# Spreading the conditioning broadcasts over the projections, and moving LayerNorm's affine steps, in a two-layer trunk

### What does this kernel compute?

```python
# DEPTH 2, SEQ 256, D_MODEL 1024, everything float32
c_act = silu(c)
for layer in range(DEPTH):
    mod = c_act @ cond_w[layer] + cond_b[layer]          # (1, 6 * 1024): the conditioning
    sh_m, sc_m, g_m, sh_f, sc_f, g_f = split(mod, 6)
    h = x * (1 + sc_m) + sh_m
    y = even_mixer(h, ...) if layer == 0 else retention_mixer(h, ...)
    x = layer_norm(ALPHA * x + g_m * y, ln_w[layer, 0], ln_b[layer, 0])
    h = x * (1 + sc_f) + sh_f
    y = swiglu(h, ...) if layer == 0 else moe_swiglu(h, ...)   # 2816 wide; 8 experts of 3584, top 2
    x = layer_norm(ALPHA * x + g_f * y, ln_w[layer, 1], ln_b[layer, 1])
# even_mixer: one projection, then a chunked gated delta rule and a windowed attention, then ev_out
# retention_mixer: per head q/k, v and gate projections (od_*), retention, head norm, then od_out
```

### What does the change do?

The broadcasts of the blocks `MIX_COND` and `END_COND` are issued elsewhere: four in levels 3 and 4, one after each of ten `ffn_up` units, two within `ffn_down`, two in the retention heads. Three row steps leave the setup (one ahead of the l2 matmuls, two within the l2 rows) and stand at levels 1, 2 and 4, and the batches are cut at the layers' border. VectorE's affine steps of the first two stages stand at the end of the stage, with weight splits between them, instead of in the following projections. In the last stage GpSimd does the affine step of tile 0, under a new semaphore, and VectorE that of tile 1.

```diff
-COND_BATCHES = (tuple((0, u) for u in FIRST_COND), tuple((0, u) for u in range(4, N_COND)) + tuple((1, u) for u in range(3)),
-                tuple((1, u) for u in range(3, N_COND)))
+COND_BATCHES = (tuple((0, u) for u in FIRST_COND), tuple((0, u) for u in range(4, N_COND)),
+                tuple((1, u) for u in range(N_COND)))
...
-LEVEL_COND = {2: (4, 5)}
-MIX_COND = (6, 7, 8, 9)
-END_COND = (((0, 10), (0, 11), (1, 0), (1, 1), (1, 2), (1, 3)), tuple((1, u) for u in range(4, 10)), ((1, 10), (1, 11)))
+LEVEL_COND = {2: (4, 5), 3: (6, 7), 4: (8, 9)}
+UP_COND = {0: (0, 10), 1: (0, 11), 2: (1, 0), 3: (1, 1), 4: (1, 2), 5: (1, 3), 6: (1, 4), 7: (1, 5), 8: (1, 6), 9: (1, 7)}
+DOWN_COND = {0: (1, 8), 2: (1, 9)}
+OD_COND = {0: 10, 1: 11}
...
# TensorE
             project(("ev_in", 3), 0)
-            cond_rows(2)
+            cond_rows()
...
             for i in range(4):
-                if i == 2:
-                    cond_rows(2)
                 pe.wait_ge(S["l2_diag"], i // 2 + 1)
...
                 if l == 1:
                     attention_scores()
+                    cond_rows()
...
-                if l % 2:
-                    cond_rows()
+                cond_rows()
                 for u in LEVEL_COND.get(l, ()):
                     cond(0, u)
...
-            for u in MIX_COND:
-                cond(0, u)
             project(("ev_out", 0), 1)
             project(("ev_out", 1), 1, steps=LAST)
-            for key in END_COND[0]:
-                cond(*key)
             turn(2, h_ready(1), BY_TILE[:2])
...
+                if u - 1 in UP_COND:
+                    cond(*UP_COND[u - 1])
                 if u:
                     ffn_turn(u - 1)
...
+                if i > 1 and i - 2 in DOWN_COND:
+                    cond(*DOWN_COND[i - 2])
                 taken(pe, "ffn_T", min(2 * i + 1, FFN // 256 - 1))
...
-            for key in END_COND[1]:
-                cond(*key)
             turn(3, h_ready(2), BY_TILE[:2])
...
+                if h - 1 in OD_COND:
+                    cond(1, OD_COND[h - 1])
                 if h:
                     weighted_values(h - 1)
...
-            for key in END_COND[2]:
-                cond(*key)
             turn(4, h_ready(3), BY_TILE)
...
# ScalarE takes the broadcasts at the same places; in normalise:
-                    keys = END_COND[stage] if stage < 3 and t == 0 else ()
-                    for key in keys[:1]:
-                        cond(*key)
                     act.wait_ge(S["norm_in"], NT * stage + t + 1)
...
-                    for key in keys[1:]:
-                        cond(*key)
...
                 split_ahead("od_g", h)
-                act.wait_ge(S["ln_done"], 2 * NT)
...
# VectorE, stage_end
-                if not part_left:
-                    affines(stage)
-
-            def affines(stage, tiles=range(NT)):
-
-                for t in tiles:
+                for t in range(NT):
+                    if part_left:
+                        split_to(part_left + 3 + t)
                     affine(stage, t)
-                dve.wait_ge(S["ln_done"], NT * stage + tiles[-1] + 1)
+                dve.wait_ge(S["ln_done"], NT * stage + NT)
...
-                if 1 <= u <= NT:
-                    affines(0, (u - 1,))
...
-                if h == 0:
-                    affines(1, (0,))
                 split_ahead("od_g", h)
-                if h == 0:
-                    affines(1, (1,))
...
             to_normalise(3, 1)
-            affine(3, 0)
             affine(3, 1)
...
# GpSimd, at its end
+            pool.wait_ge(S["ln_in"], 32 * 4)
+            pool.wait_ge(S["normed"], 3 * NT + 1)
+            G.then(tt(xs[:, 0], xs[:, 0], ln[:, 0], ALU.mult))
+            tt(xs[:, 0], xs[:, 0], ln[:, 1], ALU.add).then_inc(S["first_done"], 1)
```

More of the change, by code:

```diff
@@ L183, in pe_order @@
     o += [("go", t) for t in range(NT)] + [("cond_rows", 2)]
-    o += [("hT", 1, i) for i in (2, 3, 0, 1)] + [("cond", 0, u) for u in MIX_COND]
+    o += [("hT", 1, i) for i in (2, 3, 0, 1)]
     o += [("ev_out", u, t) for u in range(2) for t in range(NT)]
-    o += [("cond", *key) for key in END_COND[0]] + [("hT", 2, i) for i in BY_TILE[:2]]
+    o += [("hT", 2, i) for i in BY_TILE[:2]]
     for u in range(FFN // 256):
-        o += [("ffn_up", u, t) for t in range(NT)] + ([] if u else [("hT", 2, i) for i in BY_TILE[2:]])
+        o += [("ffn_up", u, t) for t in range(NT)] + ([] if u else [("hT", 2, i) for i in BY_TILE[2:]]) + ([("cond", *UP_COND[u - 1])] if u - 1 in UP_COND else [])
         o += [("ffn_T", u - 1)] if u else []
     o += [("ffn_down", t, h) for t in range(NT) for h in range(2)] + [("ffn_T", FFN // 256 - 1)]
-    o += [("cond", *key) for key in END_COND[1]] + [("hT", 3, i) for i in BY_TILE[:2]]
+    o += [("cond", *key) for key in DOWN_COND.values()]
+    o += [("hT", 3, i) for i in BY_TILE[:2]]
     for h in range(RH):
@@ L194, in pe_order @@
         if h:
+            o += [("cond", 1, OD_COND[h - 1])] if h - 1 in OD_COND else []
             o += [("ret_y", h - 1, t) for t in range(NT)]
@@ L201, in pe_order @@
     o += [("ret_y", RH - 1, t) for t in range(NT)] + [("ret_yT", RH - 1, t) for t in range(NT)]
-    o += [("cond", *key) for key in END_COND[2]] + [("hT", 4, i) for i in BY_TILE]
+    o += [("hT", 4, i) for i in BY_TILE]
     o += [("routerT",), ("router",), ("rank",)]
@@ L265 @@
     "turn_hi rows_hi nw_hi nw_lo piece_used act_hi tok_hi picked_in0 picked_in1 out_done "
-    "weighed_by scaled weighed base_ready hot_made hot_turned hot_taken result_gated back_full back_free "
+    "weighed_by scaled weighed base_ready hot_made hot_turned hot_taken result_gated back_full back_free first_done "
     "dve_step last_step over_step pool_step"
@@ L712, in _ @@
             for t in range(NT):
-                sp.wait_ge(S["ln_done"], 3 * NT + t + 1)
+                sp.wait_ge(S["ln_done" if t else "first_done"], 3 * NT + 1 if t else 1)
                 sp.dma_start(out[0, t * P:(t + 1) * P, :], xs[:, t]).then_inc(S["out_done"], 16)
@@ L1283, in cond @@
                 if l == 1:
-                    if u < 4:
-                        act.wait_ge(S["h_ready"], 4)
-                    elif u < 10:
+                    if u < 10:
                         act.wait_ge(S["h_ready"], 8)
```

### Where does the old version spend its time?

The page is one execution under the profiler, slowest core; times in us unless marked ns, Lnnn a source line. Parts: engine busy times, 40 slices in busy tenths (PEclk is TensorE's granted clock), DMA queues, the critical chain, the costliest instruction groups (busy, mean ns, idle before and its releaser), DMA issues.

```text
span 1710.9 us, 20084 instructions
## 1 busy us (share of the span) xinstructions
PE 1612.3 (94%) x7810; PEld 1291.3 (75%) x7810; DVE 1285.5 (75%) x1162; ACT 1008.8 (59%) x867; POOL 136.7 (8%) x92
## 2 busy tenths in 40 slices
PE   4987999999999999789999999999999999999996
PEld 1863766788867777578888888888888888888875
DVE  1383738655467665789898898898898888998987
ACT  1442225444344445357777777777777777777775
POOL 0420402020001001110000000000000000000004
PEclk9898999999999999889999999999999999999998
DMA  9459785965454444479999999999999999999994
GB/s 328 139 178 376 259 295 197 316 206 191 172 172 158 155 159 161 156 266 389 387 387 386 369 386 385 373 390 370 384 390 370 385 387 371 386 384 364 390 376 156
DMA packets 234370, 515.33 MB, mean 301 GB/s; under 512 B 8936, under 2 KB 40960, under 8 KB 234176
## 3 DMA queue, kind: packets, MB, share of 16 engines
q1 hardware_dynamic: 228272, 491.99, 78.6%
q0 software_dynamic: 3008, 10.20, 2.0%
q10 hardware_dynamic: 2992, 11.79, 1.9%
HBM read 507.15 MB, written 13.11 MB: 304 GB/s over the span
## 4 chain that ended last, share of the span: by engine, by line
PE 86%; DVE 7%; DMA 3%; issue 2%; ACT 2%; POOL 1%; POOLq 0%; SPq 0%; DVEq 0%
PE bank L759 25%; PE bank L761 25%; PE bank L760 25%; DMA ring<-in_cond_w 3%; PE bank L738 2%; PE bank L926 2%; PE bank L1190 1%; PE bank L754 1%; DVE arena L1793 1%; ACT w_part L1317 0%; DVE w_part L1652 0%; PE bank L1172 0%; DVE w_lo L1663 0%; PE bank L1181 0%; PE bank L771 0%
## 5 line engine op out<-in xcount | busy, mean ns | idle before, releaser
L1663 DVE TENSOR_TENSOR w_lo<-ring,w_hi 128x2048 fp32r<-128x2048 f32 x336 | 764.9, 2290 | 104.0 <-ACT w_hi L1546 102.4
L1546 ACT ACTIVATE w_hi<-ring 128x2048 fp32r<-128x2048 f32 x334 | 640.5, 1918 | 194.8 <-PE bank L761 190.4
L759 PE MATMUL bank<-w_lo,heT_hi 128*128 128x512 f32 x896 | 353.7, 395 | 3.8 <-DVE w_lo L1663 2.3
L761 PE MATMUL bank<-w_hi,heT_hi 128*128 128x512 f32 x896 | 349.7, 390 | 0.0
L760 PE MATMUL bank<-w_hi,heT_lo 128*128 128x512 f32 x896 | 348.9, 389 | 0.0
L1652 DVE TENSOR_TENSOR w_part<-ring,w_part 128x1024 fp32r<-128x1024 f32 x148 | 184.5, 1255 | 181.2 <-ACT w_part L1317 174.3
L1317 ACT ACTIVATE w_part<-ring 128x1024 fp32r<-128x1024 f32 (+1 forms) x162 | 168.9, 1049 | 233.5 <-PE bank L761 227.6
L759 PEld LDWEIGHTS bank<-w_lo,heT_hi 128*128 128x128 f32 x896 | 168.3, 188 | 39.0 <-issue 5.9
L761 PEld LDWEIGHTS bank<-w_hi,heT_hi 128*128 128x128 f32 x896 | 168.2, 188 | 35.9
L759 PE MATMUL bank<-w_part,hT_hi 128*128 128x512 f32 (+1 forms) x448 | 178.1, 398 | 17.8 <-DVE w_part L1652 12.3
L760 PEld LDWEIGHTS bank<-w_hi,heT_lo 128*128 128x128 f32 x896 | 168.4, 188 | 33.6
(11 more groups left out here) (342 smaller groups left out, 1586.3 us busy)
## 6 DMA issues: line engine op xcount, KB each, us to landing
ring<-in_moe_w_up SPq DMA_DIRECT2D x224, 1024.0 KB, 8.7
ring<-in_moe_w_down SPq DMA_DIRECT2D x112, 1024.0 KB, 7.8
ring<-in_cond_w SPq DMA_DIRECT2D x24, 2048.0 KB, 10.6
ring<-in_ffn_w_up SPq DMA_DIRECT2D x22, 1024.0 KB, 8.4
ring<-in_od_w_in SPq DMA_DIRECT2D x8, 2048.0 KB, 8.0
ring<-in_ev_w_in SPq DMA_DIRECT2D x5, 2048.0 KB, 12.5
ring<-in_ffn_w_down SPq DMA_DIRECT2D x5, 2048.0 KB, 7.6
ring<-in_od_w_in SPq DMA_DIRECT2D x8, 1024.0 KB, 7.9
```

The lines of the kernel that those rows point to most:

```text
L759: mm(bank, lhs[0], rhs[1], start=start, stop=False)
L761: return mm(bank, lhs[0], rhs[0], start=False, stop=stop)
L1546: f(w_hi[:, n % 3], half_landed(act, it, u, half), ACT.Copy) \
L1663: tt(w_lo[:, buf], at, w_hi[:, buf].bitcast(F32), ALU.subtract).then_inc(S["w_lo"], 1)
```

### How fast was the old version?

| | before |
|---|---|
| time, median of 3 runs | 1714.77 us (1712.77 to 1717.66) |
| profiled execution: time | 1712.77 us |
| profiled execution: span | 1710.9 us |
| granted TensorE clock, mean | 0.979 |
| TensorE matmul busy | 1612.3 us (94%) |
| VectorE busy | 1285.5 us (75%) |
| ScalarE busy | 1008.8 us (59%) |
| GpSimd busy | 136.7 us (8%) |
| chain that ended last | PE 86%, DVE 7%, DMA 3%, issue 2%, ACT 2%, POOL 1% |

### What was expected?

It took cond_w stops in the setup and a TensorE always busy in the levels and ffn_up as the bounds. Terms -11 + 5.5 + 3.4 - 2.5 - 2 + 8.6 + 2.7 + 5 - 1 gave about +9 us: 1724 us, 1713 to 1734.

### Did it help?

Change in run time: +1.4%.

The changed kernel takes 1739.2 us (median of 4 runs, 1739.0 to 1739.76) against 1715.57 us before (median of 4): 23.6 us more, a ratio of 1.0139 (95% interval 1.0121 to 1.0157). It is slower, as forecast, but by more than twice the 9 us of the sum, and outside the range of 1713 to 1734 us.

A forecast was written before the change was run, and what follows sets the result against it.

The forecast's parts named there:

- Ten broadcasts in ffn_up and four in ffn_down and the heads: On an always busy TensorE, ten in ffn_up add 8.6 us at 0.86 each; four in ffn_down and odd projections about 2.7.
- the six at the second stage end: Second stage end: the chain ran on VectorE there, so the six broadcasts standing there were free.
- Four broadcasts and three row steps in the levels: Levels, TensorE busy 48.00 of 48 us: row steps add 5.5 us at 1.85 each, the four cond broadcasts 3.4 us.
- 11 us saved in the setup: Delta-rule setup: row steps moved behind or out, so the second cond_w stop mostly leaves the path; 11 of 19.75 us saved.
- the forecast's terms (11 saved, 5.5 paid): Row steps leaving the setup save 11 us of cond_w stops there and cost 5.5 us in the levels.
- 2.5 us ahead of ev_out: Ahead of ev_out: removing four broadcasts, 3.43 us on the chain, gives back about 2.5 us; transposed tiles then set the start.
- 2 us at the first stage end: First stage end: six broadcasts, 5.15 us on the chain, stood partly in VectorE's normalisation; removing them saves 2 us.
- The affine steps: Back at the stage ends, 4.9 us per stage, they delay weight splits; half reaches TensorE, +5 us over two stages.
- The last tile on GpSimd: Final tile's affine step on GpSimd: saves about 1 us.

### Why the forecast had the direction and missed the size

The forecast was 1724 us, about 9 us more than before; measured were 1739.2 us, 23.6 us more.

**The main cause of the loss: broadcasts taken out of waits, where they were free and kept TensorE's clock up, and put into stretches where TensorE never waits.** Putting the eighteen moved broadcasts alone back took the changed kernel from 1739.2 to 1721.5 us, 17.7 of the 23.6 us. Sixteen of them (four in the levels, ten in ffn_up, two in ffn_down) now stand where TensorE has no pause, at 0.86 us each, 13.8 us; the two in the retention heads cost nothing, as the distances between the q/k transposes of heads 0, 1 and 2 did not change (39.96 and 40.76 us before, 39.93 and 40.77 after). The remaining 4 us are about what adding useless matmuls at the old places gave back, 3.5 us.

- **Ten broadcasts in ffn_up and four in ffn_down and the heads: right, a little high.** Forecast 8.6 and 2.7 us. The chain shows 0.86 us for each in ffn_up, where nine of them added 7.60 us; the two in ffn_down added 1.81 us and the two in the heads nothing. That the six at the second stage end had been free was right too.
- **Four broadcasts and three row steps in the levels: right.** Forecast 3.4 + 5.5 = 8.9 us, measured 9.37 us between the same points of the two chains.
- **The step that failed most: 11 us saved in the setup, of which 5.87 came.** The forecast took two cond_w transfers in the chain of waits, 9.26 and 10.49 us long, as stops of TensorE, and counted on 11 of these 19.75 us when three row steps leave the setup. The transfers were that long, but TensorE's pauses were not. It ran other matmuls while they lasted and stood for 3.00 and 1.87 us at their ends, as its timeline shows (start us, us, operation, in brackets the idle time before it and what ended it), first before and then after:

```profile
...
132.60 3.49 PE L738 MATMUL bank<-ring,mod 128*32 128x512 f32 x16 [3.00 <-DMA ring<-in_cond_w]
...
154.28 1.92 PE L738 MATMUL bank<-ring,mod 128*32 128x512 f32 x16 [1.87 <-DMA ring<-in_cond_w]
...
```

```profile
...
137.30 6.15 PE L858 MATMUL bank<-cst,arena 128*128 128x1 f32 x32 [3.56 <-ACT arena L1371]
...
```

All of TensorE's pauses between the first row step and the first level come to 10.66 us before (3.00 + 1.87 + 4.32 + 0.46 + 1.01) and 9.84 us after (3.56 + 4.80 + 0.46 + 1.02). So what the setup lost is mostly the work of the three row steps, and the levels got that work, 5.5 us. The pauses hardly shrank because another wait stood behind the first transfer: ScalarE's squares, which the l2 product needs, ended 18.4 us after the first row step in both kernels (133.10 - 114.67, 137.25 - 118.82), and the l2 product had started 21.4 us after it before. So the l2 product could start only 2.9 us earlier; TensorE idled 3.56 us ahead of it, and it took 6.15 us where it had taken 4.10. The stretch from the levels to the transposes ahead of ev_out got 1.58 us shorter, for a reason that stays open: it is 32.6 us in all four traced kernels with the three row steps in the levels and 34.2 us in both with them in the setup. In all, moving the row steps back alone gave 1741.2 us, 2 us more and within the spread, where the forecast's terms (11 saved, 5.5 paid) make it 5.5 us.

- **Two gains that were no gains: 2.5 us ahead of ev_out and 2 us at the first stage end.** The forecast expected them from taking the broadcasts away there. The chain had listed these because TensorE was busy with them last, but the wait that they stood in had another end. ev_out starts 4.24 us behind its transposes with and without them, when the weight split is done; ffn_up starts 10.50 us behind tile 0's last residual with and without the six. A chain that goes through an engine's filler work says that the filler ended last, not that the stretch would be shorter without it.
- **A cost that the forecast did not have: the clock.** Before, the granted clock was 1.00 from 260 to 320 us, with broadcasts in both waits. In the changed kernel TensorE idled 5.19 us ahead of the first stage end's transposes, and the clock was 0.92 in ev_out, 0.84 at the stage end and 0.78 at the start of ffn_up; matmuls at half clock started every 0.43 us, against 0.23 us at the full 2.4 GHz. That cost 1.50 us in ev_out and 1.52 us behind the stage end. With matmuls added at the old places that nobody reads (4 ahead of ev_out and 6 at each of the first two stage ends), the clock was 1.00 in all three stretches and the kernel 3.5 us faster. The Trainium skill says in "TensorE: Matmul & The Clock Gate", section "What's actually happening", that "the default state is throttled, and activity releases the throttle"; the two rates of 0.43 and 0.23 us and the useless work that sped the kernel up agree. Behind the second stage end 0.76 us were lost as well. The added matmuls brought only 0.2 us there, and with the affine steps alone deferred the stretch was as short as before (8.27 against 8.25 us), so the cause of this part stays open.
- **The affine steps: right in the traces.** Forecast 5 us, with half of 4.9 us per stage reaching TensorE. Deferring them alone shortened the waits on the weight splits behind them by 1.8 us at the first stage and 2.8 at the second, 4.6 us. The kernel took 1730.4 us, 8.8 us less, but it was traced in the slowest of its four runs, 5.8 us of span below the changed kernel; what the others gained beyond that no trace shows. 1.6 us of the 5.8 are a stretch at half clock between heads 2 and 3, which is absent also with the broadcasts alone put back and the affine steps left as changed, so it is no sure cost of theirs.
- **The last tile on GpSimd: wrong in sign.** Forecast 1 us saved, a term for which no row stood; the tail got 0.9 us longer (25.6 to 26.4 us from the end of the experts). Beside GpSimd's two passes VectorE's affine pass took 2.11 us instead of 1.22, and a step on one column ahead of it 1.02 instead of 0.16.

Between the sum of the forecast, +8.7 us, and the measured 23.6 us lie 14.9 us. By the traces the setup (5.1), the two gains that did not come (4.5), the clock around the first stage end (3.0) and the tail (1.9) make 14.5 us of it; the smaller deviations nearly cancel.

### What carries over to other kernels?

Work that sits on the critical chain inside a wait may be free: before counting it as a gain to remove it, look for what else ends that wait, and how late. In this kernel small matmuls in TensorE's waits cost nothing, and at the first stage end, where they reached to the end of the wait, they kept its clock up; in a stretch with TensorE busy throughout each added its full time. Likewise, a transfer in the chain is not a pause of that length: read the pause from the engine's own timeline, and expect from its removal only the distance to the next thing that would have stopped the engine.

### What did the runs show of the hardware?

Useless matmuls in TensorE's waits made the kernel 3.5 us faster: the granted clock was 1.00 instead of 0.78 to 0.92 in the 40 us around the first stage end, and the stretches there were 3.1 us shorter (1.6 and 1.5).

GpSimd held VectorE up in the tail. The timeline of the changed kernel (start us, us, engine, line, operation, tiles, forms):

```profile
...
1727.97 2.34 POOL L2366 TENSOR_TENSOR xs<-xs,ln 128x1024 f32<-128x1024 f32 x1 [2.49 <-ACT xs L1428]
...
1729.11 0.16 DVE L1700 RECIPROCAL small<-small 128x1 f32<-128x1 f32 x1 [0.36 <-ACT small L1426]
1729.31 1.02 DVE L1701 SCALAR_TENSOR_TENSOR small<-small 128x1 f32<-128x1 f32 x1
...
1730.39 2.34 POOL L2367 TENSOR_TENSOR xs<-xs,ln 128x1024 f32<-128x1024 f32 x1
1731.71 2.11 DVE L1708 TENSOR_TENSOR xs<-xs,ln 128x1024 f32<-128x1024 f32 x1 [1.38 <-ACT xs L1428]
...
```

and of the one before:

```profile
...
1702.90 0.16 DVE L1706 SCALAR_TENSOR_TENSOR small<-small 128x1 f32<-128x1 f32 x1
...
1705.38 1.22 DVE L1713 TENSOR_TENSOR xs<-xs,ln 128x1024 f32<-128x1024 f32 x1
...
```

An operation on a single column took 1.02 us instead of 0.16: it ended at 1730.33 us, as GpSimd's pass did (1727.97 + 2.34 = 1730.31). The full pass took 2.11 us instead of 1.22, which is about its own time counted from the end of GpSimd's second pass (1730.39 + 2.34 = 1732.73; 1731.71 + 2.11 = 1733.82). The reciprocal, with one tensor input, was not held (0.16 us) while the same GpSimd pass ran. The four altered kernels show the same 1.02, 2.11 and 0.16 us in their tails. In the Trainium skill, "SBUF — State Buffer", section "Who interferes with whom", a VectorE instruction with two SBUF inputs contends with a GpSimd instruction that reads SBUF, and one with at most one SBUF input, outside the two-port modes, does not; these durations agree.
